# Adding the down projection to the residual by ScalarE copies and accumulating transfers instead of VectorE adds

## The edit

In the first ten chunks VectorE's adds of the down banks to the residual go away. ScalarE copies each bank to one of four buffers (part_sum), and GpSimd issues a transfer from the buffer that adds to the residual at its destination. A copy waits until the earlier transfer of its buffer has landed. TensorE waits for the copies instead of the adds before it uses a bank again. The last chunk is still added by VectorE, after all transfers have landed. The second pair of f_hi and f_lo moves to another place in SBUF.

```diff
@@ -75,7 +75,8 @@
 U_LAST = U_PEEL + BODY
 UNITS = U_LAST + D_MODEL // NCH
 ADDS = NT * (D_MODEL // NCH)
-X_ADDS = ADDS * (1 + FF_CHUNKS)
+X_ADDS = 2 * ADDS
+COPIES = ADDS * (FF_CHUNKS - 1)
 QUADS = UNITS // 4
 
 R_MLA = len(EARLY) // 2
@@ -333,8 +334,9 @@
         pt = [arena(f"pt{i}", [P, 3 * P], F32, at) for i, at in enumerate((A_PT, A_KL, A_KL + 3 * P))]
 
         xn = arena("xn", [P, NT, D_MODEL], F32, 16 * SEQ)
-        f_hi = [arena(f"f_hi{i}", [P, 4, SEQ], F32R, 4 * SEQ * (2 * i)) for i in range(2)]
-        f_lo = [arena(f"f_lo{i}", [P, 4, SEQ], F32R, 4 * SEQ * (2 * i + 1)) for i in range(2)]
+        f_hi = [arena(f"f_hi{i}", [P, 4, SEQ], F32R, 42 * SEQ * i) for i in range(2)]
+        f_lo = [arena(f"f_lo{i}", [P, 4, SEQ], F32R, 4 * SEQ + 42 * SEQ * i) for i in range(2)]
+        part_sum = [arena(f"part_sum{i}", [P, NCH], F32, 8 * SEQ + NCH * i) for i in range(4)]
 
         xs_hi = arena("xs_hi", [P, 4, K_SET, P], F32R, 16 * SEQ)
         xs_lo = arena("xs_lo", [P, 4, K_SET, P], F32R, 24 * SEQ)
@@ -415,6 +417,8 @@
 
         x_added = sem("x_added")
         down_made = sem("down_made")
+        part_out = sem("part_out")
+        part_added = [sem(f"part_added{i}") for i in range(4)]
         ms_made, rstd_made = sem("ms_made"), sem("rstd_made")
         xn_act, xn_vec, gain_taken = sem("xn_act"), sem("xn_vec"), sem("gain_taken")
         xt_hi_made = sem("xt_hi_made")
@@ -990,7 +994,7 @@
 
                 def added(f, n):
 
-                    pe.wait_ge(x_added, layer * X_ADDS + 2 * ADDS + f * ADDS + n)
+                    pe.wait_ge(part_out, layer * COPIES + f * ADDS + n)
 
                 def gate_up(f, n0):
                     for half in range(2):
@@ -1132,7 +1136,7 @@
                                          (blocks(hi)[:, k, :], blocks(lo)[:, k, :]), k == 0, k == 3)
                         mm.then_inc(used[s] if t else down_made, 1)
                         if not last and t == 1 and c >= 2:
-                            added(f, 4)
+                            need(x_added, X_ADDS, 2 * ADDS + 4)
                             norm_turn("norm1", range(2 * c - 4, 2 * c - 2), layer + 1)
 
                 gate_up(0, U_FF)
@@ -1446,12 +1450,30 @@
                         act.activation(act_sb[:, t, :], kept[2 * t][:, :], ACT.Silu, scale=rstd_x[:, t:t + 1])\
                            .then_inc(silu_made, 1)
 
+                def copy_out(c, n0, chunk, turn=0):
+
+
+                    n = n0 + c
+                    act.wait_ge(used[n % 4], layer * QUADS + n // 4 + 2 + turn)
+                    for t in range(NT):
+                        i = c % 2 * 2 + t
+                        before = 16 * (2 * layer * (FF_CHUNKS - 1)) + chunk * 32 + c // 2 * 16
+                        if not (layer == 0 and n0 == U_SECOND + 8 and c < 2):
+                            act.wait_ge(part_added[i], before)
+                        act.activation(part_sum[i][:, :], bank[DOWN_BANKS[c][t]][:, :], ACT.Copy).then_inc(part_out, 1)
+
                 def down(f, n0, turn=0, sets=0, after_set=True):
+
+                    def between():
+                        copy_out(3, n0, f, turn)
+                        ff_turn(f + 1, TURN_BANKS, 0)
+
                     for c in range(4):
                         if c == 0 and after_set:
                             silus(f + 1)
-                        prepare(n0 + c + LEAD, turn, sets,
-                                (lambda: ff_turn(f + 1, TURN_BANKS, 0)) if c == 3 else None)
+                        if c:
+                            copy_out(c - 1, n0, f, turn)
+                        prepare(n0 + c + LEAD, turn, sets, between if c == 3 else None)
 
                 gate_up(0, U_FF)
                 gate_up_sets(1, U_SECOND)
@@ -1463,12 +1485,15 @@
                 for c in range(4):
                     if c == 0:
                         silus(FF_CHUNKS - 1)
+                    else:
+                        copy_out(c - 1, U_PEEL + 8, FF_CHUNKS - 2)
                     if c == 1 and layer == DEPTH - 1:
                         act.wait_ge(full_x, 32)
                         act.activation(w_hi_x[:, :], stage_x[:, :], ACT.Copy).then_inc(hi_made_x, 1)
                     prepare(U_PEEL + 8 + c + LEAD)
                     if c == 2:
                         ff_turn(FF_CHUNKS - 1, TURN_BANKS, 1)
+                copy_out(3, U_PEEL + 8, FF_CHUNKS - 2)
                 if layer < DEPTH - 1:
                     for c in range(4):
                         n = U_LAST + c + LEAD
@@ -1519,6 +1544,18 @@
                         if name == "diff_rms":
                             power(f"diff{arg}", 6)
                 power("norm2", NT, rstd_x)
+
+                def add_part(f, c):
+
+                    for t in range(NT):
+                        i = c % 2 * 2 + t
+                        pool.wait_ge(part_out, layer * COPIES + f * ADDS + NT * c + t + 1)
+                        pool.dma_start(resid[:, t, c * NCH:(c + 1) * NCH], part_sum[i][:, :], accum_op=ALU.add)\
+                            .then_inc(part_added[i], 16)
+
+                for f in range(FF_CHUNKS - 1):
+                    for c in range(4):
+                        add_part(f, c)
             for t in range(NT):
                 pool.wait_ge(ms_made, DEPTH * len(POW) + t + 1)
                 pool.tensor_tensor(rstd_x[:, t:t + 1], ms[:, t:t + 1], halves[:, t:t + 1], ALU.pow).then_inc(rstd_made, 1)
@@ -2047,25 +2084,13 @@
                         if n0 == U_SECOND and i == 1:
                             ff_turn(0, TURN_BANKS, 0)
 
-                def add_down(c, n0, turn=0):
-                    n = n0 + c
-                    vec.wait_ge(used[n % 4], layer * QUADS + n // 4 + 2 + turn)
-                    for t in range(NT):
-                        part = resid[:, t, c * NCH:(c + 1) * NCH]
-                        vec.tensor_tensor(part, bank[DOWN_BANKS[c][t]][:, :], part, ALU.add).then_inc(x_added, 1)
-
                 def down(f, n0, turn=0, sets=0, after_set=True):
-
-                    def between():
-                        add_down(3, n0, turn)
-                        ff_turn(f + 1, TURN_BANKS, 0)
 
                     for c in range(4):
                         if c == 0 and after_set:
                             activate(f + 1, n0 - 8, turn)
-                        if c:
-                            add_down(c - 1, n0, turn)
-                        prepare(n0 + c + LEAD, turn, sets, between if c == 3 else None)
+                        prepare(n0 + c + LEAD, turn, sets,
+                                (lambda: ff_turn(f + 1, TURN_BANKS, 0)) if c == 3 else None)
 
                 def add_last(t, c):
                     n = U_LAST + c
@@ -2125,8 +2150,6 @@
                 for c in range(4):
                     if c == 0:
                         activate(FF_CHUNKS - 1, U_PEEL, 0)
-                    else:
-                        add_down(c - 1, U_PEEL + 8)
                     if c == 1 and layer == DEPTH - 1:
                         vec.wait_ge(hi_made_x, 1)
                         vec.tensor_tensor(w_lo_x[:, :], stage_x[:, :], w_hi_x[:, :].bitcast(F32), ALU.subtract)\
@@ -2134,8 +2157,8 @@
                     if c == 3:
                         ff_turn(FF_CHUNKS - 1, TURN_BANKS, 1)
                     prepare(U_PEEL + 8 + c + LEAD)
-                add_down(3, U_PEEL + 8)
-                vec.wait_ge(x_added, layer * X_ADDS + X_ADDS)
+                for i in range(4):
+                    vec.wait_ge(part_added[i], 32 * (layer + 1) * (FF_CHUNKS - 1))
                 assert count[0] == VEC_LINKS, count[0]
                 if layer < DEPTH - 1:
                     last_down()
```

## The program it belongs to

```python
def reference(...):
    for l in range(DEPTH):                      # 2 layers
        ...                                     # mixers, x = x + mixed @ w_out[l]
        h2 = _rmsnorm(x, ffn_norm[l])
        ff = jax.nn.silu(h2 @ w_gate[l]) * (h2 @ w_up[l])      # 256 x 5632
        x = x + ff @ w_down[l]                  # 256 x 2048
    return _rmsnorm(x, final_norm)
```

## Where the time went without the edit

| | before |
|---|---|
| time, median of three runs | 2186.06 us |
| profiled execution, its own time | 2182.7 us |
| its span | 2180.9 us |
| PE (TensorE matmul) busy | 2163.1 us, 99% |
| DVE (VectorE) busy | 1715.9 us, 79% |
| ACT (ScalarE) busy | 1083.7 us, 50% |
| POOL (GpSimd) busy | 22.2 us, 1% |
| 16 DMA engines, share of the span, weights' queue | 56.1% |

### Profiler output for the unedited kernel

How to read it: one execution, slowest core, us unless ns; L and a number is a source line. 1 busy time by engine, 2 the same in 40 slices (tenths; PEclk the granted TensorE clock), 3 DMA queues, 4 the chain that set the end, 5 groups by cost and what they waited for, 6 DMA issues and landing times.

```text
span 2180.9 us, 27191 instructions
## 1 busy us (share of the span) xinstructions
PE 2163.1 (99%) x10826; PEld 1843.2 (85%) x10826; DVE 1715.9 (79%) x1938; ACT 1083.7 (50%) x1144; POOL 22.2 (1%) x24
## 2 busy tenths in 40 slices
PE   9999999999999999999999999999999999999998
PEld 7899988888888888888888999888888888888886
DVE  5576774788898888889755866747888898888887
ACT  5454543554454445445443645445555454545544
POOL 0000000000000000000000000000000000000000
PEclk9999999999999999999999999999999999999999
DMA  7543455556655665665555434555556655565664
GB/s 258 179 140 118 145 174 193 174 193 202 202 192 193 198 205 192 200 204 193 193 181 164 150 113 159 174 175 192 193 193 196 206 195 192 194 208 194 195 206 158
DMA packets 221680, 402.77 MB, mean 185 GB/s; under 512 B 13441, under 2 KB 53665, under 8 KB 221473
## 3 DMA queue, kind: packets, MB, share of 16 engines
q1 hardware_dynamic: 220880, 400.90, 56.1%
q10 hardware_dynamic: 720, 0.78, 0.1%
HBM read 399.54 MB, written 2.10 MB: 184 GB/s over the span
## 4 chain that ended last, share of the span: by engine, by line
PE 96%; DMA 2%; issue 1%; DVE 1%; ACT 1%; SPq 0%; DVEq 0%; ACTq 0%; POOLq 0%; POOL 0%
PE bank L1015 19%; PE bank L1017 19%; PE bank L1016 19%; PE bank L694 10%; PE bank L696 10%; PE bank L695 10%; PE bank L654 2%; DMA stage<-in_w_in 1%; PE bank L819 1%; DMA stage<-in_w_down 1%; PE bank L760 0%; PE bank L883 0%; ACT w_hi L1178 0%; PE bank L871 0%; PE bank L761 0%
## 5 line engine op out<-in xcount | busy, mean ns | idle before, releaser
L1535 DVE TENSOR_TENSOR w_lo<-stage,w_hi 128x2048 fp32r<-128x2048 f32 (+4 forms) x319 | 679.5, 2132 | 273.2 <-ACT w_hi L1178 272.6
L1178 ACT ACTIVATE w_hi<-stage 128x2048 fp32r<-128x2048 f32 (+4 forms) x319 | 569.4, 1787 | 392.2 <-DMA stage<-in_w_down 194.5
L694 PE MATMUL bank<-w_hi,xt_hi 128*128 128x512 f32 (+4 forms) x1048 | 376.0, 359 | 4.3 <-DVE xt_lo L1596 3.1
L696 PE MATMUL bank<-w_hi,xt_lo 128*128 128x512 f32 (+4 forms) x1048 | 369.0, 352 | 0.0
L695 PE MATMUL bank<-w_lo,xt_hi 128*128 128x512 f32 (+4 forms) x1048 | 368.6, 352 | 0.0
L1015 PE MATMUL bank<-w_hi,xt_hi 128*128 128x512 f32 x812 | 316.5, 390 | 0.1
L1017 PE MATMUL bank<-w_hi,xt_lo 128*128 128x512 f32 x812 | 316.0, 389 | 0.0
L1016 PE MATMUL bank<-w_lo,xt_hi 128*128 128x512 f32 x812 | 315.9, 389 | 0.0
L1015 PE MATMUL bank<-w_hi,f_hi 128*128 128x512 f32 x696 | 273.2, 392 | 2.2 <-DVE kept L2019 1.8
L1017 PE MATMUL bank<-w_hi,f_lo 128*128 128x512 f32 x696 | 271.1, 390 | 0.0
L1016 PE MATMUL bank<-w_lo,f_hi 128*128 128x512 f32 x696 | 270.9, 389 | 0.0
(11 more groups left out here) (258 smaller groups left out, 2821.3 us busy)
## 6 DMA issues: line engine op xcount, KB each, us to landing
stage<-in_w_gate SPq DMA_DIRECT2D x176, 512.0 KB, 3.8
stage<-in_w_up SPq DMA_DIRECT2D x176, 512.0 KB, 4.7
stage<-in_w_down SPq DMA_DIRECT2D x174, 512.0 KB, 4.5
stage<-in_w_in SPq DMA_DIRECT2D x96, 384.0 KB, 3.7
stage<-in_w_out SPq DMA_DIRECT2D x64, 512.0 KB, 4.5
stage<-in_w_in SPq DMA_DIRECT2D x54, 512.0 KB, 4.6
stage<-in_w_in SPq DMA_DIRECT2D x16, 320.0 KB, 3.4
stage<-in_w_q_b SPq DMA_DIRECT2D x12, 384.0 KB, 3.5
```

Source lines behind the costliest of these rows:

```text
L694: pe.matmul(acc, a, wh[:, i, :], start=first and i == 0, stop=False)
L696: mm = pe.matmul(acc, b, wh[:, i, :], start=False, stop=last and i == len(kts) - 1)
L1178: act.activation(w_hi[s][:, 0:kts * cols], stage[s][:, 0:kts * cols], ACT.Copy).then_inc(hi_made[s], 1)
L1535: vec.tensor_tensor(w_lo[s][:, 0:kts * cols], stage[s][:, 0:kts * cols], w_hi[s][:, 0:kts * cols].bitcast(F32), ALU.subtract).then_inc(lo_ ...
```

## Expected

TensorE was taken to bound the kernel; copies' 7 us and transfers' 5 to 18 us at 18 chunk ends, less perhaps 2 us of VectorE's relief, made about +15 us: 2199 us, range 2180 to 2235.

## Measured

The kernel now needs 3.1% more time.

The changed kernel took 2252.57 us (median of four runs, 2247.97 to 2256.91) against 2185.68 us (the kernel before, now the median of four runs), a ratio of 1.0307 with a 95% interval of 1.0285 to 1.0329: slower by 67 us, where 2199 us and at most 2235 us were forecast.

The account below looks back on a forecast made before the run.

Parts of the forecast that it names:

- What bounds the kernel: Whole kernel: TensorE bounds it, chain of waits 96% PE; removing 160 VectorE adds of 680 ns is worth nearly nothing.
- Where the new work comes in: Chunk end: two copies stand on ScalarE between weight rounding and f_hi, ahead of f_lo; margin 0.4 to 0.6 us.
- The copies' term: Chunk ends: two ScalarE copies take about 1.07 us, giving about 0.4 us new stall at each of 18, 7 us.
- The transfers' term: Chunk ends: added 256 KB transfers beside weight loads cost 0.3 to 1 us more each, 5 to 18 us.
- The tail beyond 2230 us: ScalarE: if transfers are slow, it also waits for a buffer to be added before copying again; time beyond 2230 us.
- The way to no change: Transfers fit between loads, copies hide in ScalarE's weight waits, VectorE's free time ends few TensorE waits: about 2181 us.

## Afterwards

### Why the prediction was wrong

The main cause is that the 160 added transfers make the weight loads late, and the chain behind those loads has no room for that. Without the transfers, with all copies kept, the kernel took 2194.15 us; with them 2252.57 us. So 58 of the 67 us need the transfers, and the loads ahead of the chunk ends show it: over 18 chunk ends they landed 4.72 us after their issue on average without the transfers and 6.68 us with them.

- **What bounds the kernel: right.** The prediction held that TensorE sets the pace and that VectorE's freed time is worth nearly nothing. VectorE's busy time fell from 1715.9 to 1624.6 us, and no kernel with the adds off it was faster than the kernel before, not even the one without transfers.
- **Where the new work comes in: right, but not all of it.** It named the chain at the chunk's end, from the rounding of the weights through two copies and f_hi to f_lo, with a margin of 0.4 to 0.6 us. TensorE's new waits are there: 19.0 us for f_lo over 22 times, which it named, and 18.4 us over 18 times for the copies themselves, which set the PSUM banks free and which it did not name.
- **The copies' term: right.** Forecast were 7 us; the kernel with the copies alone was 10.2 us over the kernel before (2194.15 against 2183.90 us), with 4.9 us of waits for f_lo at 17 places. What part of it the moved f_hi and f_lo have was not tried.
- **The transfers' term: the step that failed.** The prediction put them at 0.3 to 1 us a chunk end, 5 to 18 us in all, as the load on which ScalarE waits would be a little late. They measured 58 us, 3.2 us at each of 18 chunk ends; in the traces with and without them about 32 us of it are stalls of TensorE and 25 us longer busy time, most of that at the lower clock (next point). It had seen that a load takes 5.1 of a unit's 5.5 us and that transfers fall beside the very load that matters, but it gave the delay without working it out. What ran beside that load, 0.46 MB on average and so less than one pair of transfers, took 2.4 us of the 16 engines' time. And that time was not free: in the kernel before, one such load held the engines at 80% or more for 2.2 us at a stretch. So the load came 2.0 us later, about four times the margin.
- **The clock: not in the sum at all.** Behind two stalls of 0.75 and 0.92 us, close together, TensorE fell to the lower of its two clock levels (a granted clock of 0.50 from 773.6 to 776.8 us), and matmuls came 0.43 us apart instead of 0.23. That happened at 11 of the 18 chunk ends and cost 1.6 us where it was measured, so some 17 us in all by estimate. A chunk with such a fall took 67.9 us, one without 66.1 us, one of the kernel before 63.7 us. What decides it stays open: with stalls of 2.4 us together the clock stayed up at one chunk end, and with 1.6 us it fell at another. With copies of one column, where the stall was mostly a single one of about 0.9 us, the clock stayed at 1.00 for most of the feed-forward part and the kernel took 2218.48 us.
- **The tail beyond 2230 us: the time came, the cause did not.** It was to come from copies that wait for a buffer's earlier transfer. The changed kernel's trace has no such wait, so that this tail named a time near the measured one is luck. Such waits appeared, 70.7 us on 34 copies, when the copies were moved ahead of the rounding, and that kernel took 2231.4 us.
- **The way to no change: wrong.** It was that the transfers fit between the loads. In neither of the places tried did they. With the copies made early, a buffer for each of a chunk's eight copies and the transfers issued at once the kernel took 2268.81 us; with one transfer held back for each of the next eight units only 4.0 us of waits for f_lo were left and it still took 2253.96 us: at the place looked at, the weight sums waited for a load of 9.1 us, with the DMA engines' share at 0.92 to 1.00.

The two parts do not add: copies alone 10 us, transfers with one-column copies 35 us, both 67 us. They are in series on one chain of small margin, and the lower clock, which neither part alone brought more than once in the feed-forward part, came with both at most chunk ends.

That the transfers act by taking the DMA engines' time is read from landing times, shares and one comparison: with the same transfers without the add the kernel took 2248.4 us, the load landed after 6.96 us on average, and the transfers again took 2.4 us of the engines' time while it was under way, with twice the bytes moved in it (0.95 against 0.46 MB). The sum for a whole unit would have misled: a unit's load takes 3.2 us of the engines, two adding transfers 3.0 us and two plain ones 1.3 us, so that the plain ones fit into 5.4 us and the adding ones do not, and yet both kernels lost about the same.

The Trainium skill, page "DMA: Bandwidth & Descriptors", section "Queues, rings and completion order", says that each DMA engine goes round the queues for which it has work, a packet at a time. The trace agrees in so far as both queues were served in the same stretch: in the window of the late load (761.4 to 768.3 us) the loads' queue had 55.8% and the transfers' 33.2% of the 16 engines; the order of packets was not looked at. A run with half the bytes in each transfer was not made, so how the delay grows with bytes stays open, and so does whether something besides the engines' time has a part.

### What to carry to other kernels

Before work is moved from a compute engine to DMA, find the loads for which something waits, and look at the DMA engines' share while such a load is moving, not over the whole span or a whole unit: 56% overall was 80% and more for 2.2 us at a stretch while the load moved. What is put beside it delays it by about the engines' time that it takes there (2.4 us of time, 2.0 us of delay here), and on a chain with half a microsecond of margin that is a stall. Spreading the same bytes helped by 15 us but did not bring the time back, as every unit had a load. Taking time off an engine that nobody waits for buys nothing, while in a kernel that TensorE bounds a stall of 1.7 us cost 1.6 us again in clock at the chunk end shown.

### What the runs showed of the hardware that was not expected

- A transfer that adds at its destination took 1.5 us of all 16 engines for 256 KB (10.8% of 2249.3 us over 160), the plain one 0.67 us (4.8% of 2247.5 us over 160), with 23,040 and 12,800 packets; GpSimd needed 906 ns to issue the one and 546 ns for the other. Beside loads the adding one landed after a median of 5.8 us, the plain one after 3.5 us. These are prices beside loads: the engines' share rose to 1.13 there, so the packets' times overlap and are no clean cost.
- The plain transfers made the awaited load no less late than the adding ones (6.96 and 6.68 us on average), since more of their bytes fell beside it.
- TensorE's granted clock fell to 0.50 (from 773.6 to 776.8 us) after two stalls of 0.75 and 0.92 us; behind a single stall of 0.92 us it stayed at 1.00, and so it did at 7 of 18 chunk ends with two.
- Freeing a chain made the kernel slower: with the copies made early and eight buffers instead of four, where no copy waits for a transfer of its chunk, the time rose from 2231.4 to 2268.81 us.
